# Hybrid decoder layer on eight cores: own buffers for the compressed branch, position term as extra columns, one weight unit kept over the half boundary, new order tables

### What does this kernel compute?

```python
h = x @ w_in                       # columns split into the mixers' inputs
...
def compress(t, pe, w1, w2):       # 63 blocks of 32 tokens, stride 16, 2 groups x 64
    blocks = t[:, blk_idx] + pe[None, None, :, None, :]
    flat = blocks.transpose(0, 1, 3, 2, 4).reshape(B, n_cmp, G, CMP_LEN * dk)
    return jax.nn.gelu(flat @ w1) @ w2
kc_b = compress(k_c, pe_k, w1k, w2k)
vc_b = compress(v_c, pe_v, w1v, w2v)
...                                # p_cmp: softmax of q against kc_b, masked
imp = jnp.einsum('bgsc,cj->bgsj', ...)      # importance of the 16 selection blocks
rank = where(valid, where(forced, BIG, imp), -BIG); _, sel = lax.top_k(rank, 8)
...                                # attention over selected blocks and over a window
out = LayerNorm(ALPHA * x + (g_a*(o_a @ w_br_a) + g_b*(o_b @ w_br_b) + g_c*(o_c @ w_br_c)) @ w_out + ple)
```

### Which lines change?

1. `kv_c` and `w1`, the inputs of the compressed branch, get buffers of their own. `w1` is loaded near the start; the keys and values come back from DRAM in two steps (`kvl.0`, `kvl.1`), after each half; `nh` moves from behind the own half-units' start into the second half, and the small constants of the branch are loaded near the start into free parts of `mg`.
2. The position term was 16 matmuls of one column per `nh`. Now the position encodings stand in two more columns behind the 128 of the data, and each of the 16 matmuls takes 129 columns.
3. The last unit of the first half (`rv1`) is the first of the second half and stays in its slot with its split: 24 units instead of 25.
4. Each unit is loaded as two halves with a semaphore of its own for each, and the constants are loaded in two lists, the first of them shorter.
5. Substitution in eight pieces instead of four, the ranking in two events (`nrank.0`, `nrank.1`) instead of one (`nsel`), retention pairs in a new order, and new tables for all engines.

```diff
-SUB_COLS = (range(0, 9), range(9, 16), range(16, 23), range(23, SUB - 1))
+SUB_COLS = (range(0, 5), range(5, 9), range(9, 12), range(12, 16), range(16, 19), range(19, 23), range(23, 27), range(27, SUB - 1))
...
+KV_COLS = 2 * NC + CMP_LEN // CMP_STRIDE
...
-RING_ORDER = (4, 5, 2, 3, 0, 1, 6)
+RING_ORDER = (4, 5, 0, 1, 2, 3, 6)
...
-HALF_UNITS = ("vs gk0 gk1 gv0 gv1 cc kk rk0 rv0 rk1 rv1".split(),
-              "rk0 rv0 vs gk0 gk1 gv0 gv1 rk1 rv1 cc kk vw gq0 gq1".split())
-OWN_JOBS = "rz gz rq nz pg0 nq pg1 m0 m5 m1 m3 m2 m4".split()
+HALF_UNITS = ("rv0 gk0 gk1 vs gv0 gv1 rk0 cc kk rk1 rv1".split(),
+              "rv1 gk0 gk1 vs gv0 gv1 cc rk1 rk0 rv0 kk vw gq0 gq1".split())
+RET_ORDER = ((0, 0), (0, 1), (1, 1), (1, 0))
+OWN_JOBS = "rq nq rz gz nz pg0 pg1 m0 m1 m3 m2 m4 m5".split()
...
-            u = len(units)
-            units.append(name)
+            if not units or units[-1] != name:
+                units.append(name)
+            u = len(units) - 1
...
-        kv_c = room(3 * NMAT * P, 2, 2, CMP_STRIDE // 2, NC)
-        w1 = room(4 * NMAT * P, CMP_LEN // 2, P)
+        kv_c, w1 = sb("kv_c", 2, CMP_STRIDE // 2, KV_COLS), sb("w1", CMP_LEN // 2, P)
...
-                    sp.dma_start(unit_slot(w_raw, u), io["units"][A_ROW[UNITS[u]]]).then_inc(w_loaded[u % 2], 16)
+                    slot = 2 * (u % 2) + h
+                    sp.dma_start(w_raw[:, slot], io["units"][A_ROW[UNITS[u]], :, h * HALF_UNIT:(h + 1) * HALF_UNIT]).then_inc(w_loaded[slot], 16)
...
-                elif kind == "nload":
-
-                    sp.wait_ge(d_full, D_AT["U", NT - 1, len(LEVELS) - 1] + 1)
-                    sp.wait_ge(d_free, max(D_AT["AT",], D_AT["RO",]) + 1)
+                elif kind == "w1":
+                    c = ev[1]
+                    if c:
+                        sp.wait_ge(a_full, A_AT["nh", 0] + 1)
+                    sp.dma_start(w1[:], io["w1"][c]).then_inc(w1_loaded, 16)
+                elif kind == "pe":
+                    for c in range(2):
+                        sp.dma_start(kv_c[:, c, :, 2 * NC:], io["pe_t"][:, c]).then_inc(pe_loaded, 16)
+                elif kind == "kvl":
+                    half = ev[1]
                     for s in range(2):
-                        sp.wait_ge(nsa_stored[s], 16 * 2)
...
                     for l in range(CMP_LEN // 2):
                         turn_of, shift = l % (CMP_STRIDE // 2), l // (CMP_STRIDE // 2)
-                        mm(bank[:, 0:2 * (NC - 1)], w1[:, l], kv_c[:, c, :, turn_of, shift:shift + NC - 1],
-                           start=l == 0, stop=l == CMP_LEN // 2 - 1)
-                    for l in range(CMP_LEN // 2):
-                        last = mm(bank[:, 2 * NC:2 * NC + 1], w1[:, l], pe_t[:, c, l:l + 1], start=l == 0, stop=l == CMP_LEN // 2 - 1)
+                        last = mm(bank[:, 0:2 * NC + 1], w1[:, l], kv_c[:, c, turn_of, shift:shift + 2 * NC + 1],
+                                  start=l == 0, stop=l == CMP_LEN // 2 - 1)
                     last.then_inc(a_full, 1)
```

The middle of TensorE's table, before and after:

```diff
-    V.6 p1 S.6 p5 KS.7 p1 V.7 nqT O ns.0.2 ns.1.2 ns.2.2 oT.0 nh.0 p7 nh.1 p1 nkv p1 ncs.0 p1 ncs.1 p3 ncT.0 ncT.1 p1 ns.0.0
+    knT.1.3 Dc.1 p1 E.4 p1 G.4 p1 turn.1.4 p2 E.5 turn.1.5 G.5 p3 E.6 p1 G.6 turn.1.6 p3 E.7 turn.1.7 p1 G.7 p1 E.8 KS.4 p13
+    nh.0 p2 RS.1.1 RkT.1 p2 nh.1 p6 RkT.0 p6 RS.1.0 p1 Z.4.0 Z.5.0 U.4.0 W.4.0 Z.6.0 U.5.0 W.5.0 Z.7.0 U.6.0 W.6.0 Z.4.1 U.7.0
...
+    nkv p1 qT p5 RqT p1 RS2 nqT p2 ncs.0 p1 RO p2 qnT p1 ncs.1 AT qdT p6 ncT.0 ncT.1 p6 ns.0.2 ns.1.2 O p6 ns.0.0 p1 ns.0.1
```

More of the change, by code:

```diff
@@ L111, in shared @@
     return GROUPS[g][0] in A_UNITS
+UNIT_END, OWN_PART = {}, {}
+_used = 0
+for _g, (_n, _half, _what, _us) in enumerate(GROUPS):
+    for _j, _u in enumerate(_us):
+        if shared(_g):
+            UNIT_END[_u] = _g
+        else:
+            _ends = _j == len(_us) - 1
+            _used += not _ends
+            OWN_PART[_u] = (_g, _used, _ends)
 def slot_of(j):
@@ L137 @@
[L137 to L145, removed]
@@ new lines @@
+    knT.0.3 split.5.1 knT.0.2 knT.0.1 knT.0.0 Dc.0 E.0 p1 silu.0.4 split.6.0 silu.0.5 split.6.1 E.1 p1 silu.0.6 p1 E.2 split.7.0
+    silu.0.7 E.3 split.7.1 p2 split.8.0 p1 split.8.1 p1 split.9.0 p1 split.9.1 split.10.0 split.10.1 p2 split.11.0 p1 split.11.1
+    p1 xs.1.0 xs.1.1 p1 xs.1.2 Z.0.0 Z.1.0 xs.1.3 Z.2.0 Z.3.0 Z.0.1 V.0 Z.1.1 Z.2.1 Z.3.1 V.1 p1 split.12.0 split.12.1 p1 V.2
+    silu.1.0 p1 silu.1.1 split.13.0 split.13.1 p1 V.3 turn.1.0 turn.1.1 p1 silu.1.2 turn.1.2 split.14.0 silu.1.3 p1 split.14.1
@@ new lines @@
+    turn.1.3 p1 kstd.1 prepB.1 split.15.0 p1 knT.1.0 split.15.1 knT.1.2 knT.1.1 knT.1.3 Dc.1 p1 E.4 silu.1.4 split.16.0
+    split.16.1 silu.1.5 p1 E.5 silu.1.6 E.6 p1 silu.1.7 split.17.0 split.17.1 E.7 p1 E.8 p1 split.18.0 p1 split.18.1 p1
+    split.19.0 nh.0 split.19.1 p1 RkT.1 nh.1 p1 split.20.0 p1 RkT.0 split.20.1 p1 Z.4.0 split.21.0 Z.5.0 split.21.1 Z.6.0 Z.7.0
+    Z.4.1 Z.5.1 V.4 Z.6.1 Z.7.1 p1 V.5 p1 split.22.0 V.6 p1 split.22.1 vwT split.23.0 p1 split.23.1 V.7 own_split.0 p1
+    own_split.1 p1 own_split.2 p1 own_split.3 own_split.4 own_split.5 qsilu own_split.6 qT p1 own_split.7 own_split.8
@@ L156 @@
+    own_split.65 own_split.66 own_split.67 own_split.68 own_split.69 mT.0 own_split.70 mT.1 own_split.71 own_split.72
+    own_split.73
 """
 DVE_ORDER = """
-    xs.0.0 split.0.0 split.0.1 xs.0.1 xs.0.2 xs.0.3 split.1.0 split.1.1 prepA.0 start prepC.0 split.2.0 split.2.1 conv.0.0
-    conv.0.1 conv.0.2 split.3.0 split.3.1 prepD.0 conv.0.3 conv.0.4 split.4.0 split.4.1 knorm.0 conv.0.5 split.5.0 split.5.1
-    conv.0.6 knorm2.0 turn.0.4 split.6.0 conv.0.7 split.6.1 turn.0.5 turn.0.6 turn.0.7 split.7.0 split.7.1 split.8.0 split.8.1
@@ L162 @@
[L162 to L170, removed]
@@ L180 @@
-    own_split.66 p1 no.7 own_split.67 own_split.68 oT.2 p2 own_split.69 mT.0 own_split.70 own_split.71 mT.1 own_split.72 p1
-    own_split.73 p1
+    start split.0.0 xs.0.0 split.0.1 xs.0.1 xs.0.2 xs.0.3 split.1.0 split.1.1 split.2.0 conv.0.0 split.2.1 conv.0.1 conv.0.2
+    split.3.0 split.3.1 conv.0.3 split.4.0 knorm.0 split.4.1 prepA.0 knorm2.0 prepC.0 split.5.0 conv.0.4 split.5.1 conv.0.5 G.0
+    turn.0.4 prepD.0 split.6.0 conv.0.6 split.6.1 G.1 turn.0.5 conv.0.7 G.2 turn.0.6 split.7.0 split.7.1 G.3 turn.0.7 rot.0.0.0
@@ new lines @@
+    subst.0.0 rot.0.0.1 split.8.0 subst.0.1 split.8.1 subst.0.2 subst.0.3 split.9.0 split.9.1 subst.0.4 subst.0.5 split.10.0
+    split.10.1 subst.0.6 rot.0.1.0 subst.0.7 RS.0.0 rot.0.1.1 split.11.0 split.11.1 xs.1.0 RS.0.1 xs.1.1 xs.1.2 U.0.0 xs.1.3
+    W.0.0 U.1.0 U.2.0 W.2.0 W.1.0 U.0.1 U.3.0 W.3.0 S.0 U.1.1 KS.1 U.2.1 U.3.1 S.1 KS.2 split.12.0 split.12.1 conv.1.0 S.2
+    conv.1.1 KS.3 split.13.0 split.13.1 S.3 conv.1.2 conv.1.3 split.14.0 split.14.1 knorm.1 prepA.1 knorm2.1 prepC.1 split.15.0
@@ new lines @@
+    split.15.1 conv.1.4 conv.1.5 G.4 turn.1.4 prepD.1 conv.1.6 split.16.0 G.5 turn.1.5 split.16.1 conv.1.7 G.6 turn.1.6
+    split.17.0 turn.1.7 split.17.1 G.7 KS.4 subst.1.0 subst.1.1 split.18.0 split.18.1 rot.1.1.0 subst.1.2 subst.1.3 rot.1.1.1
+    subst.1.4 subst.1.5 split.19.0 rot.1.0.0 subst.1.6 split.19.1 subst.1.7 rot.1.0.1 RS.1.1 split.20.0 split.20.1 RS.1.0
+    split.21.0 U.4.0 W.4.0 U.5.0 W.5.0 split.21.1 U.6.0 W.6.0 U.7.0 U.4.1 W.7.0 U.5.1 S.4 U.6.1 KS.5 U.7.1 S.5 KS.6 split.22.0
+    S.6 split.22.1 KS.7 split.23.0 split.23.1 own_split.0 own_split.1 own_split.2 qconv own_split.3 own_split.4 own_split.5
@@ L187 @@
+    rot.1.1.0 rot.1.1.1 rot.1.0.0 rot.1.0.1 B.4 B.5 B.6 B.7 rotq nrank.0 nrank.1
 """
 SP_ORDER = """
-    x.0.0 load.0 x.0.1 x.0.2 x.0.3 load.1 start load.2 load.3 load.4 load.5 load.6 cc_out.0.0 load.7 cc_out.0.1 load.8 load.9
-    sub.0 sub2.0 load.10 load.11 x.1.0 x.1.1 x.1.2 x.1.3 load.12 sub3.0 sub4.0 load.13 load.14 load.15 load.16 load.17 load.18
-    load.19 load.20 sub.1 load.21 sub2.1 cc_out.1.0 load.22 cc_out.1.1 load.23 load.24 own_load.0 own_load.1 own_load.2
-    own_load.3 sub3.1 sub4.1 own_load.4 own_load.5 own_load.6 own_load.7 own_load.8 own_load.9 own_load.10 own_load.11
@@ L198 @@
-    own_load.50 own_load.51 own_load.52 own_load.53 own_load.54 own_load.55 own_load.56 own_load.57 own_load.58 own_load.59
-    own_load.60 own_load.61 own_load.62 own_load.63 own_load.64 own_load.65 own_load.66 own_load.67 own_load.68 own_load.69
-    own_load.70 own_load.71 own_load.72 own_load.73
+    load.0.0 x.0.0 load.0.1 x.0.1 x.0.2 x.0.3 load.1.0 load.1.1 start pe load.2.0 load.2.1 start2 w1.0 load.3.0 load.3.1
+    load.4.0 load.4.1 load.5.0 load.5.1 load.6.0 load.6.1 load.7.0 load.7.1 sub.0 sub2.0 load.8.0 load.8.1 cc_out.0.0 load.9.0
@@ new lines @@
+    load.9.1 cc_out.0.1 load.10.0 load.10.1 kvl.0 load.11.0 load.11.1 sub3.0 x.1.0 x.1.1 sub4.0 x.1.2 x.1.3 load.12.0 load.12.1
+    load.13.0 load.13.1 load.14.0 load.14.1 load.15.0 load.15.1 load.16.0 load.16.1 load.17.0 load.17.1 cc_out.1.0 sub.1 sub2.1
+    load.18.0 load.18.1 cc_out.1.1 kvl.1 load.19.0 load.19.1 w1.1 load.20.0 load.20.1 sub3.1 sub4.1 load.21.0 load.21.1
```

(91 more changed lines are left out.)

144 lines of the change are left out of this document (76 added, 68 removed).

### What did one profiled run look like?

How to read it: one execution, slowest core, us unless ns; L and a number is a source line. 1 busy time by engine, 2 the same in 40 slices (tenths; PEclk the granted TensorE clock), 3 DMA queues, 4 the chain that set the end, 5 groups by cost and what they waited for, 6 DMA issues and landing times.

```text
span 628.1 us, 8781 instructions; the slowest of 8 cores (612.7 to 628.1 us)
## 1 busy us (share of the span) xinstructions
PE 563.2 (90%) x3401; PEld 486.8 (78%) x3401; DVE 413.4 (66%) x781; ACT 286.7 (46%) x408; POOL 83.6 (13%) x103
## 2 busy tenths in 40 slices
...
GB/s 233 130 67 93 109 85 151 67 119 120 149 124 13 68 64 6 109 93 68 68 118 101 202 136 268 153 242 150 244 339 185 164 198 207 230 2 102 67 135 67
DMA packets 41672, 82.33 MB, mean 131 GB/s; under 512 B 24608, under 2 KB 25632, under 8 KB 38048
## 3 DMA queue, kind: packets, MB, share of 16 engines
...
HBM read 78.62 MB, written 3.15 MB: 130 GB/s over the span
## 4 chain that ended last, share of the span: by engine, by line
PE 70%; DVE 12%; DMA 7%; SPq 4%; POOL 3%; issue 2%; ACT 2%; DVEq 0%; POOLq 0%
PE acc L697 16%; PE acc L698 15%; PE acc L699 15%; DMA w_raw_sb<-units 4%; POOL rot_tmp_sb L638 3%; PE bank_d L992 2%; PE bank_d L976 2%; PE bank_t L720 2%; SPq L596 2%; DVE w_lo_sb L1256 2%; PE bank_a L944 2%; PE bank_a L828 1%; PE bank_a L947 1%; DVE steps_sb L1348 1%; DVE steps_sb L1346 1%
## 5 line engine op out<-in xcount | busy, mean ns | idle before, releaser
L697 PE MATMUL acc<-w_hi_sb,x_hi_sb 128*128 128x256 f32 (+2 forms) x378 | 127.4, 337 | 25.1 <-DVE w_lo_sb L1256 21.4
L1256 DVE TENSOR_TENSOR w_lo_sb<-w_raw_sb,w_hi_sb 128x1024 fp32r<-128x1024 f32 x92 | 114.7, 1267 | 39.6 <-ACT w_hi_sb L1087 39.2
L698 PE MATMUL acc<-w_lo_sb,x_hi_sb 128*128 128x256 f32 (+2 forms) x378 | 121.2, 321 | 0.0
L699 PE MATMUL acc<-w_hi_sb,x_lo_sb 128*128 128x256 f32 (+2 forms) x378 | 120.9, 320 | 0.0
L1087 ACT ACTIVATE w_hi_sb<-w_raw_sb 128x1024 fp32r<-128x1024 f32 x92 | 94.8, 1055 | 51.9 <-DMA w_raw_sb<-units 26.9
L697 PEld LDWEIGHTS acc<-w_hi_sb,x_hi_sb 128*128 128x128 f32 x378 | 80.1, 212 | 33.2 <-DVE w_lo_sb L1256 21.1
L697 PE MATMUL acc<-x_hi_sb,w_hi_sb 128*128 128x512 f32 (+2 forms) x224 | 88.2, 394 | 4.4 <-DVE w_lo_sb L1256 4.1
L699 PE MATMUL acc<-x_hi_sb,w_lo_sb 128*128 128x512 f32 (+2 forms) x224 | 85.2, 380 | 0.0
L698 PE MATMUL acc<-x_lo_sb,w_hi_sb 128*128 128x512 f32 (+2 forms) x224 | 85.2, 380 | 0.0
L698 PEld LDWEIGHTS acc<-w_lo_sb,x_hi_sb 128*128 128x128 f32 x378 | 80.2, 212 | 3.0 <-issue 1.0
L699 PEld LDWEIGHTS acc<-w_hi_sb,x_lo_sb 128*128 128x128 f32 x378 | 79.9, 211 | 3.0
...
...
## 6 DMA issues: line engine op xcount, KB each, us to landing
...
```

Source lines behind the costliest of these rows:

```text
L697: mm(dst, left_hi, right_hi, start=first, stop=False, skip_group_check=True)
L698: mm(dst, left_hi, right_lo, start=False, stop=False, skip_group_check=True)
L699: return mm(dst, left_lo, right_hi, start=False, stop=last, skip_group_check=True)
L1256: dve.tensor_tensor(w_l, w_r, w_h.bitcast(F32), ALU.subtract).then_inc(w_split, 1)
```

### How long did it take before?

| | us |
|---|---|
| median of 3 runs | 631.08 (630.78 to 636.28) |
| profiled execution | 629.98, span of its slowest core 628.1 |
| TensorE busy | 563.2 (90%), 3401 matmuls |
| VectorE busy | 413.4 (66%) |
| ScalarE busy | 286.7 (46%) |
| GpSimd busy | 83.6 (13%) |
| mean granted TensorE clock, 8 cores | 0.948 to 0.968 |

### What was expected?

TensorE was taken to bound the kernel, busy 563.2 of 628.1 us. Terms of 9.4 + 4.4 + 3 + 3 + 3 + 3 = 26 us, less 1 us given back, made 631 - 25 = 606 us, range 595 to 620 us.

### What happened to the run time?

The kernel now needs 6.2% less time.

The changed kernel takes 592.71 us (median of 4 runs, 592.37 to 593.67); the kernel before takes 630.93 us beside it (4 runs, 628.06 to 636.28). The ratio is 0.9385, with a 95% interval of 0.9307 to 0.9464: 38 us less. The range given was 595 to 620 us.

What follows compares the result with a forecast made beforehand.

Steps and rivals of the forecast that it cites:

- The start: First matmul's 12.8 us wait for a whole unit's load and splits: half a unit and fewer queued constants give 3 us back.
- Position term: Compressed branch: 32 one-column matmuls, 4.75 us for keys and 4.65 us for values, removed outright, so 9.4 us go.
- The wait for the branch's inputs: Compressed branch: own buffers, loaded earlier, close TensorE's 4.4 us wait.
- 3 us of clock: After that wait, through the one-column matmuls: clock 0.66; at 1.00 the 11 us stretch would be some 3 us shorter.
- Loads in halves: Kernel start: half a unit is enough to start the first matmul; counted within the 3 us expected there.
- Half boundary: 8.1 us idle in 160:200: an already split unit needs no load and saves splits, but x tiles must land; 3 us.
- Selection: 7.7 us TensorE idle in 490:504, VectorE busy: ranking in two pieces, set earlier among weight splits, should give 3 us.
- 1 us given back for more transfer issues: Sync queue: 1 us subtracted from the gain for added transfer issues between weight loads.
- The way to 640 us: Rival: sync-queue issues delay weights and new tables open as much idle time; 640 us; slower by over 1%: 0.04.
- The sum: Whole kernel: removed matmul time plus closed TensorE idle time, added to 26 us, less 1 us: 606 us.

### Why was the prediction right in its direction and 13 us short?

The gain of 38 us has no single cause; three parts carry most of it. Undoing one part of the changed kernel at a time costs: 15.1 us with the compressed branch's keys and values fetched in one block and its matmuls run behind the other work (607.8 us), 10.1 us with the 160-column unit first (602.8 us), 10.1 us with the position term in one-column matmuls (602.8 us), 6.0 us with weight units loaded whole (598.7 us), 0.7 us with the kept unit loaded twice (593.4 us). Held against the kernel before as measured beside each, the same five are 12.8, 12.5, 12.2, 3.7 and 3.1 us. So the first three lie at 10 to 15 us each, and their order is not settled. Their sums, 42 and 44 us, are above the gain: the parts overlap. The substitution in eight pieces, the ranking in two, the new retention order, the shorter list of constants and the smaller `dynamic_dma_scratch_size` were not undone by themselves.

On TensorE, on the slowest cores, 11.7 us of the 25.4 us less busy time are the branch's matmuls, and 7.0 us are the start, as far as widening the first unit in the old kernel shows it (563.2 to 556.2 us); 6.7 us of busy time are not assigned.

- The start, predicted 3 us: this step failed. It took the wait of 12.8 us before the first matmul for all that the start costs. That wait did fall by 3.0 us, to 9.8. But the 96 matmuls of 160 columns behind it ran at the lower level, 0.213 us apart, and the 512-column ones after them too, until 25 us after the first. With 256 columns in the first unit of the old kernel the upper level came 3.3 us after the first matmul, on the core profiled, and the kernel went from 628.5 to 620.3 us. The diff named the new first unit, and the sum had no term for it; 8 us more at the start bring 606 us to 598, inside the range. The Trainium skill gives in "TensorE: Matmul & The Clock Gate", section "Back-to-back issue gap", N ÷ 1.2 ns from start to start for isolated matmuls at the lower level; in a stream of weight loads and matmuls, it says, both set the spacing. The trace agrees with the N ÷ 1.2 ns for 256 and 512 columns (0.213 and 0.427 us) and differs for 160, where it gives 0.133 us and the trace has 0.213; the measurement decides.
- Position term, predicted 9.4 us: right; putting it back costs 10.1 us. The removed matmuls were TensorE's own time, and 8.1 us of it show as busy time when they are put back.
- The wait for the branch's inputs, predicted 4.4 us and 3 us of clock: the wait is gone, as predicted. No run puts the old shared buffer back in the new kernel, so these 7.4 us were not measured alone. The late place costs more, up to 15.1 us, and only in part by the term's own mechanism: 3.8 and 2.4 us of waits for the branch, 2.7 us at a lower clock in its first matmuls, and 3.3 us of a wait for split weights in the stretch that the early matmuls had filled. In the kernel before, the sync queue issued the branch's 16 small transfers in one block of 13.7 us, and no weight load could be issued meanwhile:

```profile
428.01 13.68 SPq L596 DMA_DIRECT2D area_sb<-nsa_dram  x16
441.73 1.55 SPq L547 DMA_DIRECT2D w_raw_sb<-halves  x3
```

  There it cost TensorE little beyond the 4.4 us: in 430:490 it waited 0.2 us for split weights. How much of the 15.1 us is the block and how much the place of the matmuls, no run separates. In the old kernel, with buffers of its own for the branch, one block of transfers ahead of own half-unit 4 against five pieces between own half-units 12 and 21 was worth 7.5 us (624.6 to 617.2 us).
- Loads in halves: counted at the start alone, within those 3 us. Undoing them costs 6.0 us, 3.8 us of it in the first wait on the slowest cores. This is a smaller part of what the sum missed.
- Half boundary, predicted 3 us for the kept unit: probably too much; undoing it costs 0.7 us, or 3.1 by the kernel before beside it. The term had no wait to rest on: of the 8.1 us idle there in the kernel before, 3.9 us were for `rows_sb` and 3.6 us for the new x tiles, and none for a weight. The idle time fell to 2.6 us, and with the unit loaded twice it is 4.4, so most of that gain stayed.
- Selection, predicted 3 us: the trace has 5.9 us idle there now, against 7.7. No run isolates it.
- 1 us given back for more transfer issues: not seen. The way to 640 us, issues that hold weights back, is real: 17 transfers put ahead of a wanted load in the old kernel gave one wait of 13.9 us. The new tables issue them eight at a time, at 134 and 295 us, and no such wait appears.
- The sum took each saving as additive under any order. With the old tables, the branch's own buffers and 15 of 16 one-column matmuls less took only 3.1 us off the 620.3 us of the wide first unit: TensorE was busy 11.8 us less and idle 7.5 us more, and waits for split weights went from 25.3 to 29.0 us. With the new tables idle time fell as well. Which part of the new order does this, no run shows.

The 5 us between 598 and 592.7 us stay open between the halves, the branch's early place and the new tables.
